# A hybrid decoder layer on eight cores: attention rebuilt with queries on partitions and a softmax maximum

**Profile.** The page is one execution under the profiler, slowest core; times in us unless marked ns, Lnnn a source line. Parts: engine busy times, 40 slices in busy tenths (PEclk is TensorE's granted clock), DMA queues, the critical chain, the costliest instruction groups (busy, mean ns, idle before and its releaser), DMA issues.

```text
span 1467.9 us, 27849 instructions; the slowest of 8 cores (1453.8 to 1467.9 us)
## 1 busy us (share of the span) xinstructions
PE 1263.3 (86%) x9508; PEld 721.1 (49%) x9508; DVE 640.8 (44%) x1363; ACT 572.5 (39%) x1201; POOL 93.5 (6%) x179
## 2 busy tenths in 40 slices
PE   0596889897999999988999799799689889879977
PEld 0354545453565446555564465444474545444433
DVE  0233443226566445444325466635305432546625
ACT  3423433116545533444214544442304431445512
POOL 0000000000010000000000110001000000101010
PEclk9799999999999999999999899899759999989999
DMA  9947553863688669633463555286953447466374
GB/s 191 146 106 120 104 102 87 144 115 65 107 134 151 123 117 188 183 66 58 79 123 58 99 102 88 35 167 103 226 97 57 82 80 143 79 109 113 59 130 111
DMA packets 36215, 163.25 MB, mean 111 GB/s; under 512 B 4656, under 2 KB 7600, under 8 KB 29232
## 3 DMA queue, kind: packets, MB, share of 16 engines
q0 software_dynamic: 27120, 130.62, 52.4%
q1 hardware_dynamic: 8960, 30.85, 6.5%
HBM read 282.11 MB, written 13.89 MB: 202 GB/s over the span
## 4 chain that ended last, share of the span: by engine, by line
PE 54%; DVE 14%; ACT 12%; DMA 10%; issue 9%; DVEq 1%; ACTq 1%; SPq 0%; POOL 0%; POOLq 0%
PE ps L366 36%; PE ps L703 11%; DVE B_sb L1255 5%; DVE C_sb L1250 4%; ACT ge L917 4%; DMA arena<-cv 3%; PE ps L572 2%; ACT pT L843 2%; DMA x<-xin 2%; DMA ring<-wmg_t 2%; PE ps L520 2%; DMA ring<-wdn_t 2%; ACT hT L780 2%; DVE pT L1125 2%; ACT xn L758 1%
## 5 line engine op out<-in xcount | busy, mean ns | idle before, releaser
L366 PE MATMUL ps<-hT,ring 128*128 128x512 bf16 (+2 forms) x4608 | 759.6, 322 | 54.1 <-ACT hT L780 19.9
L366 PEld LDWEIGHTS ps<-hT,ring 128*128 128x128 bf16 x4608 | 414.4, 99 | 364.5 <-issue 95.9
L703 PE MATMUL ps<-ring,arena 128*128 128x512 bf16 x748 | 167.5, 384 | 18.3 <-DMA ring<-wdn_t 17.7
L917 ACT ACTIVATE ge<-B_sb 128x512 bf16<-128x512 bf16 (+2 forms) x132 | 66.6, 505 | 172.5 <-DVE B_sb L1255 172.5
L366 PE MATMUL ps<-arena,ring 128*128 128x512 bf16 (+2 forms) x768 | 125.8, 317 | 0.0
L703 PEld LDWEIGHTS ps<-ring,arena 128*128 128x128 bf16 x748 | 73.1, 99 | 106.9 <-issue 24.5
L1262 DVE TENSOR_TENSOR arena<-ps,ge 128x512 bf16<-128x512 f32 (+2 forms) x132 | 70.8, 536 | 102.9 <-ACT ge L917 102.0
L366 PEld LDWEIGHTS ps<-arena,ring 128*128 128x128 bf16 x768 | 70.1, 98 | 48.2
L882 ACT ACTIVATE sga<-ps 128x512 bf16<-128x512 f32 (+2 forms) x48 | 22.7, 473 | 163.8 <-PE ps L366 111.5
L843 ACT ACTIVATE pT<-ps 128x1024 bf16<-128x1024 f32 (+1 forms) x68 | 63.7, 943 | 54.5 <-PE ps L551 54.4
L1207 DVE TENSOR_TENSOR C_sb<-ps,sga 128x512 bf16<-128x512 f32 (+2 forms) x48 | 25.7, 536 | 133.6 <-PE ps L366 132.8
(11 more groups left out here) (127 smaller groups left out, 1063.6 us busy)
## 6 DMA issues: line engine op xcount, KB each, us to landing
ring<-wup_t POOLq DMA_DIRECT2D x66, 512.0 KB, 5.8
ring<-wmg_t POOLq DMA_DIRECT2D x24, 1024.0 KB, 9.1
ring<-wcv_t POOLq DMA_DIRECT2D x24, 768.0 KB, 9.5
ring<-wdn_t POOLq DMA_DIRECT2D x12, 768.0 KB, 8.4
x<-xin SPq DMA_DIRECT2D x17, 512.0 KB, 13.8
y<-x SPq DMA_DIRECT2D x17, 512.0 KB, 8.7
ring<-wadaT_t POOLq DMA_DIRECT2D x8, 1024.0 KB, 14.1
ring<-wdn_t POOLq DMA_DIRECT2D x12, 640.0 KB, 8.3
```

The lines of the kernel that those rows point to most:

```text
L366: ins = e.matmul(ps[:, b, 0:n], lhsT=lhs(kc), rhs=rhs(kc), start=(kc == 0), stop=(kc == 7))
L703: ins = e.matmul(ps[:, tt, 0:512], lhsT=AR[:, jf, tt * 128:(tt + 1) * 128], rhs=wv[:, jf - a, :], start=(jf == 0), stop=(jf == NJF - 1))
L917: e.activation(out=ge[buf][:, 0:n], in_=B_sb[buf][:, 0:n], func=AF.Gelu).then_inc(S["act_ge"], tick("act_ge", ci, jf, gi))
```

**Starting point.**

| what | measured |
|---|---|
| profiled execution, its own time | 1469.44 us |
| its span, slowest core | 1467.9 us |
| spans of the 8 cores | 1453.8 to 1467.9 us |
| busy: PE, DVE, ACT, POOL | 1263.3, 640.8, 572.5, 93.5 us |
| window 102 to 256 (conv stage of chunk 0, first gates): PE, DVE, ACT | 125.64, 60.78, 55.57 us |
| window 1026 to 1072: PE, DVE, ACT, granted clock | 25.88, 13.42, 11.94 us, 0.74 |
| window 1095 to 1187 (conv stage of chunk 2): PE, DVE, ACT | 83.33, 43.59, 37.62 us |
| wait of PE for the first wcv weights | 8.0 us, once |
| chain that ended last: PE, DVE, ACT, DMA, issue | 54%, 14%, 12%, 10%, 9% |

**Computes.**

```python
# D_MODEL 1024, 16 heads of 64, 4 kv heads, WINDOW 128, D_FF 2816
def _sink_attend(q, k, v, dist, valid, sinks):
    s = jnp.einsum('...qhgd,...khd->...hgqk', q, k).astype(jnp.float32) * (HEAD_DIM ** -0.5)
    s = s - _alibi_slopes()[:, :, None, None] * dist[..., None, None, :, :]
    s = jnp.where(valid[..., None, None, :, :], s, NEG_INF)
    sink = sinks.astype(jnp.float32)[:, :, None, None]
    m = jnp.maximum(jnp.max(s, axis=-1, keepdims=True), sink)
    p = jnp.exp(s - m)
    p = p / (jnp.sum(p, axis=-1, keepdims=True) + jnp.exp(sink - m))
    return jnp.einsum('...hgqk,...khd->...qhgd', p.astype(v.dtype), v)

def _layer(...):
    h = _rmsnorm(x, norm1_g) * (1.0 + sc1) + sh1
    proj = h @ w_in
    b_gate, c_gate, xa, q, k, v, ga, gb = jnp.split(proj, cuts, axis=-1)
    u = c_gate * xa
    uc, new_conv = _causal_conv(u, conv_buf, conv_w)
    ya = (b_gate * uc) @ w_conv_out
    o, k_state, v_state = attend(q, k, v, attn_sinks.reshape(N_KV_HEADS, GROUP))
    yb = o @ w_attn_out
    mixed = jax.nn.sigmoid(ga) * ya + jax.nn.sigmoid(gb) * yb
    x = x + g1 * (mixed @ w_mix_out)
    h2 = _rmsnorm(x, norm2_g) * (1.0 + sc2) + sh2
    a, val = jnp.split(h2 @ w_up, 2, axis=-1)
    ac, new_ffn = _causal_conv(a, ffn_buf, ffn_conv_w)
    x = x + g2 * ((jax.nn.gelu(ac, approximate=False) * val) @ w_down)
```

**Change tried.** Scores have queries on the partitions (128 x 4 heads x 256 keys). q is scaled by 0.125/slope when it leaves PSUM; VectorE adds one distance table for all heads, takes the row maximum and makes the negated maximum with the sink; ScalarE takes the exponential with slope and bias, head by head. TensorE then transposes the weights ("T"), ScalarE copies them to SBUF, "PV" multiplies them by v with a column of ones beside it (65 columns), VectorE divides, and TensorE transposes the block's output ("oT"). T(k-1) and PV(k-2) stand in the step of S(k). The last tap-sum of the convolution ("U") is moved behind the next "c1"; its diagonals are made once, at the start. Sample attention has rows (head, token): scores against cached and new keys start inside the q and k stage, transposes and values inside the conv stage. w_down comes in three pieces, of 8, 8 and 6 row blocks, and the ring no longer restarts at 0 for the first of them. The load of the cached keys (half its former size) is moved to just behind the first w_q piece of chunk 2.

```diff
-DOWN_JF = [(0, 6), (6, 12), (12, 17), (17, 22)]
+DOWN_JF = [(0, 8), (8, 16), (16, 22)]
...
 def order_qk(ci):
-        for gi in range(2):
+        for gi in ((1, 0) if ci == LAST else (0, 1)):
...
+        if ci == LAST and u == ("k", 2, 0):
+            out.append(("sS", 0, 0))
...
 def order_conv(ci):
+    for j in range(8):
+        for gi in range(2):
+            segs.append([("c1", j, gi)] + ([late] if late else []))
+            segs.append([("B", j, gi)])
+            late = ("U", j, gi)
...
+    if ci == LAST:
+        out += segs.pop(0) + [("sT",)] + segs.pop(0) + [("sPV",)]
+    nstep = len(att) + 2
+    nseg = len(segs)
+    done = 0
+    for k in range(nstep):
+        if k < len(att):
+            out.append(("S",) + att[k])
+        want = ((k + 1) * nseg) // nstep
+        here = segs[done:want]
+        done = want
+        if here:
+            out += here[0]
+        if 1 <= k <= len(att):
+            out.append(("T",) + att[k - 1])
+        if len(here) > 1:
+            for seg in here[1:]:
+                out += seg
+        if k >= 2:
+            qb, hk = att[k - 2]
+            if hk == 0 and qb > 0:
+                out.append(("oT", qb - 1))
+            out.append(("PV", qb, hk))
...
 def ring_plan():
-        if head + size > RING or (key[0] == "wdn" and key[2:] == (0, 0)):
+        if head + size > RING:
             head = 0
...
 # pe_program
+            def scores(ci, qb, hk):
+                take(0, 1)
+                k0, nk = qs + kbs[0] * 128, len(kbs) * 128
+                for hh in (0, 1, 2, 3):
+                    half, chunk = hh % 2, 2 * hk + hh // 2
+                    ins = e.matmul(ps[:, half, (hh // 2) * 256:(hh // 2) * 256 + nk], lhsT=AR[half * 64:(half + 1) * 64, chunk, qs:qs + 128],
+                                   rhs=kT[half * 64:(half + 1) * 64, hk, k0:k0 + nk], start=True, stop=True)
+                held[0] = held[1] = [("dve_S", (ci, qb, hk))]
...
+            def transposes(ci, qb, hk):
+                take(4)
+                e.wait_ge(S["act_P"], at("act_P", ci, qb, hk))
+                for hh in range(4):
+                    for kb in kbs:
+                        i = hh * 2 + kb
+                        ins = e.transpose(ps_bf[:, 4, i * 128:(i + 1) * 128], P[hk % 2][:, i * 128:(i + 1) * 128], ident_b[:])
...
+            def values(ci, qb, hk):
+                take(5)
+                e.wait_ge(S["act_PT"], at("act_PT", ci, qb, hk))
+                for hh in range(4):
+                    for kb in kbs:
+                        i = hh * 2 + kb
+                        ins = e.matmul(ps[:, 5, hh * 65:(hh + 1) * 65], lhsT=PTs[hk % 2][:, i * 128:(i + 1) * 128],
+                                       rhs=vsb[:, qb + kb, hk, :], start=(kb == kbs[0]), stop=(kb == 1))
...
 # act_program
+            def softmax(ci, qb, hk):
+                e.wait_ge(S["dve_m"], at("dve_m", ci, qb, hk))
+                for hh in range(4):
+                    lo, hi = hh * 256 + kbs[0] * 128, hh * 256 + 256
+                    ins = e.activation(out=P[sl][:, lo:hi], in_=nlog[sl][:, lo:hi], func=AF.Exp, scale=SLOPE[4 * hk + hh], bias=mneg[sl][:, hh:hh + 1])
+                ins.then_inc(S["act_P"], tick("act_P", ci, qb, hk))
+                e.wait_ge(S["dve_t4"], at("dve_t4", ci, qb, hk))
+                e.activation(out=es[hk][:], in_=es[hk][:], func=AF.Exp).then_inc(S["act_es"], tick("act_es", ci, qb, hk))
...
+            def transposed(ci, qb, hk):
+                e.wait_ge(S["pe_PT"], at("pe_PT", ci, qb, hk))
+                    e.activation(out=PTs[sl][:], in_=ps_bf[:, 4, 0:1024], func=AF.Copy).then_inc(S["act_PT"], tick("act_PT", ci, qb, hk))
...
 # dve_program
+            def softmax(ci, qb, hk):
+                e.wait_ge(S["pe_S"], at("pe_S", ci, qb, hk))
+                e.tensor_tensor(out=biased, in0=scored, in1=base[:, off:256].unsqueeze(1).unsqueeze(1).to_broadcast([128, 2, 2, nk]),
+                                op=ALU.add).then_inc(S["dve_S"], tick("dve_S", ci, qb, hk))
+                e.wait_ge(S["dve_S"], at("dve_S", ci, qb, hk))
+                e.tensor_reduce(out=mneg[sl][:], in_=nlog[sl][:, :].rearrange("p (h k) -> p h k", k=256)[:, :, off:256], op=ALU.max,
+                                axis=AX.X).then_inc(S["dve_mx4"], tick("dve_mx4", ci, qb, hk, 0))
+                e.wait_ge(S["dve_mx4"], at("dve_mx4", ci, qb, hk, 0))
+                e.tensor_tensor(out=mneg[sl][:], in0=mneg[sl][:], in1=nslope16[:, 4 * hk:4 * hk + 4], op=ALU.mult)
+                e.wait_ge(S["dve_mx4"], at("dve_mx4", ci, qb, hk, 1))
+                e.tensor_tensor(out=mneg[sl][:], in0=mneg[sl][:], in1=nsink16[:, 4 * hk:4 * hk + 4], op=ALU.min)
+                e.wait_ge(S["dve_m"], at("dve_m", ci, qb, hk))
+                e.tensor_tensor(out=es[hk][:], in0=mneg[sl][:], in1=sink16[:, 4 * hk:4 * hk + 4], op=ALU.add)
...
+            def attended(ci, qb, hk):
+                e.wait_ge(S["pe_PV"], at("pe_PV", ci, qb, hk))
+                e.wait_ge(S["act_es"], at("act_es", ci, qb, hk))
+                e.tensor_tensor(out=rc[sl][:], in0=po[:, :, 64], in1=es[hk][:], op=ALU.add)
+                e.wait_ge(S["dve_den"], at("dve_den", ci, qb, hk))
+                e.reciprocal(out=rc[sl][:], in_=rc[sl][:]).then_inc(S["dve_rc"], tick("dve_rc", ci, qb, hk))
+                e.wait_ge(S["dve_rc"], at("dve_rc", ci, qb, hk))
+                e.tensor_tensor(out=o_sb[qb % 2][:, hk * 256:(hk + 1) * 256].rearrange("p (h d) -> p h d", d=64), in0=po[:, :, 0:64],
+                                in1=rc[sl][:].unsqueeze(2).to_broadcast([128, 4, 64]), op=ALU.mult)
...
 # pool_program
-                if key == ("wk", 0):
-                    e.dma_start(out=Dp[:], in_=Dp_d).then_inc(S["d_Dp"], 16)
+                if key == ("wq", LAST, 0):
+                    e.wait_ge(S["pe_dn"], at("pe_dn", LAST - 1, 1, NPC - 1, ntiles(LAST - 1) - 1))
+                    e.dma_start(out=kc[:, :, :, 0:128], in_=ckT_d).then_inc(S["d_kc"], 16)
                 if key == ("wv", LAST):
-                    e.wait_ge(S["pe_dn"], at("pe_dn", LAST - 1, 1, 3, ntiles(LAST - 1) - 1))
-                    e.dma_start(out=ar_o, in_=ckT_d[:, 0:6, :]).then_inc(S["d_kc"], 16)
-                    e.dma_start(out=kcx[:, :, :, :, :].rearrange("p b s h k -> p (b s h k)"), in_=ckT_d[:, 6:8, :]).then_inc(S["d_kc"], 16)
                     e.dma_start(out=vc, in_=cv.rearrange("s k d -> k s d")).then_inc(S["d_vc"], 16)
```

More of the change, by code:

```diff
@@ L30 @@
 NW = 6
-DOWN_JF = [(0, 6), (6, 12), (12, 17), (17, 22)]
+DOWN_JF = [(0, 8), (8, 16), (16, 22)]
+NPC = len(DOWN_JF)
+SLOPE = [2.0 ** (-0.5 * (h + 1)) for h in range(16)]
 SH1, SC1, SH2, SC2 = 0, 8, 16, 24
@@ L68, in order_qk @@
     for i, u in enumerate(units):
+        if ci == LAST and u == ("k", 2, 0):
+            out.append(("sS", 0, 0))
         out.append(u)
+        if ci == LAST and i >= 22:
+            out.append(("sX", i - 22, 0))
         if ci > 0:
@@ L74, in order_qk @@
             out.append(between.pop(0))
-    return out
-def order_conv(ci):
-    nqb = ntiles(ci) - 1 if ci == LAST else ntiles(ci)
-    att = [(qb, hk) for qb in range(nqb) for hk in range(4)]
-    segs = [(s, j, gi) for j in range(8) for gi in range(2) for s in (1, 2)]
-    adas = [("adaT", u) for u in range(4, 8)] + [("adaG", u) for u in range(2)] if ci == 0 else []
[L83 to L94, removed]
+    if ci == LAST:
+        out.append(("sX", 2, 0))
@@ new lines, in order_qk, with qk_banks, v_bank, attention_units @@
+    return out
+def qk_banks(ci):
+    banks, after = [], 0
+    for kind, j, gi in order_qk(ci):
+        if kind == "sS":
+            after = 1
+        elif kind in ("q", "k"):
+            banks.append(len(banks) % (2 if after else 4))
+    return banks
+def v_bank(ci, tt):
+    return tt % (2 if ci == LAST else 4)
+def attention_units(ci):
+    nqb = ntiles(ci) - 1 if ci == LAST else ntiles(ci)
+    return [(qb, hk) for qb in range(nqb) for hk in range(4)]
+def order_conv(ci):
+    att = attention_units(ci)
+    segs, late = [], None
+    for j in range(8):
[3 more added lines that the diff above has]
+            late = ("U", j, gi)
+    adas = [("adaT", u) for u in range(4, 8)] + [("adaG", u) for u in range(2)] if ci == 0 else []
+    out = []
+    if ci == LAST:
+        out += segs.pop(0) + [("sT",)] + segs.pop(0) + [("sPV",)]
[20 more added lines that the diff above has]
+            out.append(("PV", qb, hk))
+        if adas and here and here[-1][0][0] == "B" and here[-1][0][2] == 1:
@@ L95, in order_conv @@
             out.append(adas.pop(0))
-    for a in att[ai:]:
-        out += [("S",) + a, ("PV",) + a]
+    out.append(late)
+    out.append(("oT", att[-1][0]))
+    assert not adas
     return out
@@ L136, in order_down @@
             for tt in range(2):
-                out += [("dn", 1, p, tt) for p in range(3)]
+                out += [("dn", 1, p, tt) for p in range(NPC - 1)]
             for tt in range(2):
-                out.append(("dn", 1, 3, tt))
```

(117 more changed lines are left out.)

649 lines of the change are left out of this document (349 added, 300 removed).

**After the run.** The edit cost 9.2% of the run time.

The changed kernel takes 1610.99 us (median of 4 runs, 1604.87 to 1635.99) against 1473.62 us on the same chip: ratio 1.0921, 95% interval 1.0874 to 1.0967.

What follows compares the result with a forecast made beforehand. The prediction took VectorE to become the limit of the conv stages in place of TensorE. Its terms, 28 + 2 + 10 - 18 - 13 = +9, gave 1482 us, range 1457 to 1515.

Steps and rivals of the forecast that it cites:

- The step that failed: Conv stages: VectorE's new work, 4.8 us per unit, needs some 135 us in a stage that took 112, becoming the limit.
- Chunk 1, +28: Conv stage of chunk 1: 28 us longer, with VectorE as the limit for 24 units.
- Chunk 0, +10 less 8: Chunk 0: 10 us longer, given idle time and a half-width first block; less 8 for a weight wait the dropped mask may remove.
- Chunk 2, +10 and -18 for the samples: Chunk 2: 10 us longer with only 16 units; sample attention 18 net shorter, value matmuls falling from 544 to 144.
- w_down, -13: Down stages: without the forced ring restart, the 17.7 us of waits for w_down mostly go, saving 13 us.
- The rival that the prediction named: Two long stages grow only 15 us together, savings of 31 win: about 1458 us; chance of faster 0.27.

**Why the prediction was wrong.**

The prediction was 1482 us, slower by 9; the changed kernel takes 1607.3 us against 1473.6, slower by 134 (by the medians of all runs 1611.0, slower by 137). The direction was right, the size not, and the time lies far outside the range of 1457 to 1515.

**The main cause of the outcome is the order of ScalarE's list, not the amount of work.** In every step of the conv stages the exponentials, which must wait for VectorE's maximum, stand ahead of the projection's evacuation and of the copy of the transposed weights. ScalarE waited 88.9 us for the maximum in the 176.6 us stage of chunk 1, and VectorE and TensorE waited for ScalarE in turn. With only ScalarE's order altered, so that the exponentials come behind both, the same kernel takes 1510 us: 97 of the 134 us are gone, with the same instructions. With the exponentials behind the evacuation alone it takes 1569 us: 38 us come from the evacuations, and 59 more when the copy goes ahead as well. The copy also keeps the one PSUM bank that the weight transposes and the output transposes share.

**The step that failed.** The prediction counted VectorE's new work for a unit at 4.8 us, found some 135 us for a stage of 112, and said that VectorE "becomes the limit". It took one engine's load for the length of the stage, that is, it took for granted that the engines overlap; that an engine's list could hold back work whose input was ready had no term in its sum. The durations were right: the two wide passes were put at 1.23 us and measured 1.215 and 1.22, the small operations at 167 ns and measured about 163, and the 256-column one at 0.42 and measured 0.425. The gap between dependent operations was put at 0.18 us and was about 0.1, so a unit is nearer 4.3 us. (The Trainium skill, page "VectorE: DVE Perf Modes", section on the TRN2 errata, gives (N+151)/0.96 ns for an f32 tensor_tensor add, measured at N = 512 and 2,048; for N = 1,024 that makes an estimated 1,224 ns. The trace agrees within 1%: 1,215 ns, with one operand in PSUM.) But VectorE was busy only 105.6 us, 60% of that stage, which took 176.6 us. With the order mended it takes 134.0, near the 140 of the forecast, and VectorE is near its limit there: busy, or in gaps of at most 0.2 us between its operations, for 122 of the 134 us. The forecast was that of a kernel whose engines run ahead of one another, and this one's could not. A smaller slip: the 57.69 us of VectorE that it built on belong to a window of 125 us that holds 12 us of the gates; in the stage itself it was 53.31.

TensorE's own time in these stages, where it now also transposes the weights and the output, had no term in the sum either. In chunk 1 it was busy 98.2 us before and 107.6 in the fastest kernel with the new attention, the reordered one with the maximum cut short: 9 us.

The Trainium skill, page "Perfetto Trace Analysis", section "Identifying the Most-Contended Engine", says to optimize the engine with the highest occupancy first, and judges TensorE by other measures than its busy share. In the changed stage VectorE is at 60% and ScalarE at 47%, and one exponential in place of four on ScalarE took 25 us off the kernel; so the occupancy did not show all that could be gained. No run shortened VectorE's work in that kernel, so what the page's first choice would have given is open.

**Chunk 1, +28: measured +64. Chunk 0, +10 less 8: measured +49, and +4 ahead of it.** The same cause, the order of ScalarE's list. The wait for the first convolution weights, which was to vanish with the 2 MB mask, went only from 8.0 to 6.8 us.

**Chunk 2, +10 and -18 for the samples: measured +36 together.** The value matmuls did fall: before, they filled 28 us (1071.1 to 1099), after, 6 us (1200.4 to 1206.4). Yet the chunk up to the first scores of the prompt took 81.7 us against 85.5: 4 less, though it now holds two projections of the conv stage, about 7 us. From there to the gates it took 127.9 us against 88.5: the prompt attention had the same trouble as in the other chunks, 39 us of it in place of 10. And the weight load behind the cached keys, which the prediction named and put into its net, cost TensorE 15.5 us of waiting: GpSimd's list issued the keys ahead of the second w_q piece, and the keys had to wait for the end of the chunk before. With the keys issued behind that piece the kernel takes 1594 us, 13 less.

**w_down, -13: right.** Put alone into the kernel before (three pieces, no restart, the norm transposes placed to suit) it is worth 16 us (ratio 0.9895), and TensorE's wait for these weights falls from 17.7 to 0.5 us. In the changed kernel the wait is 0.5 us too: the down stage of chunk 1 gave 10 us and the last chunk behind its conv stage 9, where TensorE had waited 9.4 and 8.2 us for w_down before; the down stage of chunk 0 took 3 more on this core.

**The clock.** The prediction said nothing of it for the conv stages. The mean granted clock of the stages of chunks 0 and 1 fell from 0.96 and 0.98 to 0.83 and 0.86, with TensorE idling in every step: 51 of the 176.6 us of chunk 1 were granted 0.50, the lower of the levels 1.2 and 2.4 GHz, against 3.4 us before. With the order mended it was 0.95 in chunk 1. TensorE's busy time in the stage of chunk 1, for the same work, is 115.7 us in the one and 109.8 in the other. That the clock follows the idling, and did not cause it, is what these two runs suggest; no run isolated it.

**The rival that the prediction named,** 1458 us because VectorE's passes overlap the projections and the handovers are cheap, had the handovers right as cheap (0.1 us where the prediction put 0.18) and the overlap wrong. That the direction came out as predicted is in part luck: the prediction had the kernel slower because VectorE becomes the limit, and most of the 134 us have another cause.

**What is left with the order mended.** The reordered kernel is still 37 us above the one before. From its first scores to its last tap-sum the three conv stages took 151.3, 132.5 and 104.8 us on its slowest core, and 137.2, 112.4 and 87.9 before: 14, 20 and 17 us more, where the prediction had 10, 28 and 10. So its mechanism, VectorE as the limit, is about the right size once ScalarE's list no longer holds the steps back; w_down's 16 us come off these 51. 27 us go when the maximum is cut short, and 13 went with the key load in the kernel that was not reordered; that they would also go in the reordered one is not shown. What holds the rest of the stages, beyond the 9 us of TensorE's own in chunk 1, stays open.

**What to carry to other kernels.**

When a change makes one engine wait in the middle of a software pipeline for a result of the same step, write down each engine's list for one step and follow the wait round: whatever stands behind the waiting instruction is late by that wait, also work whose input was long ready. An engine that is half busy can set the pace so. Put the instruction that waits for the freshest result behind the step's work that is ready; here that alone was worth 97 us of 1607. Then ask the same of every PSUM bank that two kinds of work share, and of the DMA list.

**What the runs showed of the hardware that was not expected.**

Four exponentials of 256 f32 columns from SBUF, issued back to back, took 1.70 us (496 ns each in the profile, overlapping), while one exponential of the same 1,024 columns took 1.15 us, and one copy of 1,024 bf16 columns out of PSUM on the same engine 1.00 us. Cutting the keys that the maximum reads from 256 to 16 for each of four heads brought the reduction from 1,220 to 220 ns, so that nearly all of it goes with the columns read. Between two VectorE operations of which the second waits for the first through a semaphore, some 0.1 us pass, for widths from 4 to 1,024 columns.
